# The routed experts' gate and up products as three products of split operands, and gathers that skip unused places

## The edit

The gate and up weights and the transposed rows are split into a high part (ScalarE, rounded to float32r) and a low part (VectorE, the difference), and each float32 matmul becomes three float32r ones. The wait that frees a gate or up buffer becomes the wait for its low part. Gathers get a bound, so that places with no token move no data; the row buffers are cleared once. ScalarE now works one block ahead.

```diff
-                                sp.wait_ge(y_ready if k == 2 else gu_ready, it * U + (j - 1))
+                                if k == 2:
+                                    sp.wait_ge(y_ready, it * U + (j - 1))
+                                else:
+                                    sp.wait_ge(glo_ready, it * (2 * U) + (2 * (j - 2) + k + 1))
...
-                    pool.indirect_dma_start(rows[:, r, :], None, sc["h2"], bass.IndirectOffsetOnAxis(ap=index[:, r, 0:1], axis=0)).then_inc(rows_in[r], 16)
+                    pool.indirect_dma_start(rows[:, r, :], None, sc["h2"], bass.IndirectOffsetOnAxis(ap=index[:, r, 0:1], axis=0),
+                                            bounds_check=T - 1, oob_is_err=False).then_inc(rows_in[r], 16)
...
                     for k in range(2):
-                        pe.wait_ge(w_in[k][r], it * (U * 8) + 16 * (j // 2 + 1))
+                        pe.wait_ge(glo_ready, it * (2 * U) + (2 * j + k + 1))
                         for f in range(NF):
-                            wv = w[:, r, k, :].rearrange("p (c q f) -> p c f q", c=KC, f=NF)
+                            n = 0
                             for c in range(KC):
-                                last = pe.matmul(pG[:, k, f * BLK:(f + 1) * BLK], wv[:, c, f, :], xT[:, r, c, :], start=(c == 0), stop=(c == KC - 1))
+                                for wt, xt in ((ghi, xhi), (ghi, xlo), (glo, xhi)):
+                                    last = pe.matmul(pG[:, k, f * BLK:(f + 1) * BLK], wt[:, r, k, f, c, :], xt[:, r, c, :],
+                                                     start=(n == 0), stop=(n == 3 * KC - 1))
+                                    n += 1
...
+                def gu_high(it, j, k):
+                    r = j % 2
+                    act.wait_ge(w_in[k][r], it * (U * 8) + 16 * (j // 2 + 1))
+                    if seen(it, j, 2):
+                        act.wait_ge(gu_ready, it * U + (j - 1))
+                    act.activation(ghi[:, r, k, :, :, :], w[:, r, k, :].rearrange("p (c q f) -> p f c q", c=KC, f=NF), ACT.Copy).then_inc(ghi_ready, 1)
...
                 def body(it, which):     # ScalarE
                     for j in range(U):
+                        if which != "last" or j < U - 1:
+                            gu_high(it, j + 1, 0)
+                            rows_high(it, j + 1, 0)
+                            gu_high(it, j + 1, 1)
+                            rows_high(it, j + 1, 1)
+                            rows_high(it, j + 1, 2)
                         w_high(it, j)
                         gate(it, j)
                         hid_high(it, j)
...
+                def gu_low(it, j, k):
+                    r = j % 2
+                    dve.wait_ge(ghi_ready, it * (2 * U) + (2 * j + k + 1))
+                    if seen(it, j, 2):
+                        dve.wait_ge(gu_ready, it * U + (j - 1))
+                    dve.tensor_tensor(glo[:, r, k, :, :, :], w[:, r, k, :].rearrange("p (c q f) -> p f c q", c=KC, f=NF),
+                                      ghi[:, r, k, :, :, :].bitcast(F32), ALU.subtract).then_inc(glo_ready, 1)
...
                 def body(it, which):     # VectorE
                     for j in range(U):
-                        ahead = which != "last" or j < U - 1
-                        if ahead:
-                            take_rows(it, j + 1, 0)
+                        if which != "last" or j < U - 1:
+                            gu_low(it, j + 1, 0)
+                            rows_low(it, j + 1, 0)
+                            gu_low(it, j + 1, 1)
+                            rows_low(it, j + 1, 1)
+                            rows_low(it, j + 1, 2)
+                        gate(it, j)
                         w_low(it, j)
-                        if ahead:
-                            take_rows(it, j + 1, 1)
-                            take_rows(it, j + 1, 2)
-                        gate(it, j)
```

More of the change, by code:

```diff
@@ L1996, in phase_experts @@
         tail = sb("rows_tail", [P, 2, QW])
-        xT = sb("xT", [P, 2, KC, BLK])
+        ghi = sb("w_gu_hi", [P, 2, 2, NF, KC, P], F32R)
+        glo = sb("w_gu_lo", [P, 2, 2, NF, KC, P], F32R)
+        xhi = sb("xT_hi", [P, 2, KC, BLK], F32R)
+        xlo = sb("xT_lo", [P, 2, KC, BLK], F32R)
         silu = sb("silu_e", [P, NF, BLK])
@@ L2010, in phase_experts @@
         y_out = sem("e_y_out")
+        rows_clear = sem("e_rows_clear")
         index_ready = sem("e_index_ready")
@@ L2013, in phase_experts @@
         x_psum = sem("e_x_psum")
-        xT_ready = sem("e_xT_ready")
+        xhi_ready = sem("e_xhi_ready")
+        xlo_ready = sem("e_xlo_ready")
+        ghi_ready = sem("e_ghi_ready")
+        glo_ready = sem("e_glo_ready")
         whi_ready = sem("e_whi_ready")
@@ L2058, in gather @@
                     pool.nop(nofuse=True)
-                    pool.indirect_dma_start(rows[:, r, :], None, sc["h2"], bass.IndirectOffsetOnAxis(ap=index[:, r, 0:1], axis=0)).then_inc(rows_in[r], 16)
-                    pool.indirect_dma_start(tail[:, r, :], None, h2_quarters, bass.IndirectOffsetOnAxis(ap=index[:, r, 1:2], axis=0)).then_inc(rows_in[r], 16)
+                    pool.indirect_dma_start(rows[:, r, :], None, sc["h2"], bass.IndirectOffsetOnAxis(ap=index[:, r, 0:1], axis=0),
+                                            bounds_check=T - 1, oob_is_err=False).then_inc(rows_in[r], 16)
+                    pool.indirect_dma_start(tail[:, r, :], None, h2_quarters, bass.IndirectOffsetOnAxis(ap=index[:, r, 1:2], axis=0),
+                                            bounds_check=QT * T - 1, oob_is_err=False).then_inc(rows_in[r], 16)
                 def aim(it, j):
@@ L2084, in body @@
                             scatter(old, j)
+                pool.memset(rows[:, :, :], 0.0).then_inc(rows_clear, 1)
+                pool.memset(tail[:, :, :], 0.0).then_inc(rows_clear, 1)
+                pool.wait_ge(rows_clear, 2)
                 for it in range(LAG):
@@ L2104, in turn_rows @@
                     if seen(it, j, 1):
-                        pe.wait_ge(xT_ready, it * (3 * U) + (3 * (j - 1) + q + 1))
+                        pe.wait_ge(xlo_ready, it * (3 * U) + (3 * (j - 1) + q + 1))
                     if q < 2:
@@ L2116, in gate_up @@
                     r = j % 2
-                    pe.wait_ge(xT_ready, it * (3 * U) + (3 * j + 3))
+                    pe.wait_ge(xlo_ready, it * (3 * U) + (3 * j + 3))
                     if seen(it, j, 1):
@@ L2166, in _, with rows_high @@
             def _(act):
+                def gu_high(it, j, k):
[4 more added lines that the diff above has]
+                    act.activation(ghi[:, r, k, :, :, :], w[:, r, k, :].rearrange("p (c q f) -> p f c q", c=KC, f=NF), ACT.Copy).then_inc(ghi_ready, 1)
+                def rows_high(it, j, q):
+                    r = j % 2
+                    act.wait_ge(x_psum, it * (3 * U) + (3 * j + q + 1))
+                    if seen(it, j, 2):
+                        act.wait_ge(gu_ready, it * U + (j - 1))
+                    if q < 2:
+                        act.activation(xhi[:, r, 4 * q:4 * q + 4, :P], pX[:, q, :].rearrange("p (c t) -> p c t", t=P), ACT.Copy).then_inc(xhi_ready, 1)
+                    else:
+                        act.activation(xhi[:, r, :, P:].rearrange("p (q c) t -> p q c t", c=JC),
+                                       pX[:, q, :JC * P].rearrange("p (c q t) -> p q c t", c=JC, q=QT), ACT.Copy).then_inc(xhi_ready, 1)
                 def w_high(it, j):
@@ L2200, in body @@
                             put(it, j - 1)
+                for k in range(2):
+                    gu_high(0, 0, k)
+                for q in range(3):
+                    rows_high(0, 0, q)
                 body(0, "first")
                 last = load_last(act)
-                with act.Fori(1, last + 1) as it:
+                with act.Fori(1, last) as it:
                     body(it, "middle")
+                body(last, "last")
                 put(last, U - 1)
@@ L2208, in _, with rows_low @@
             def _(dve):
-                def take_rows(it, j, q):
+                def gu_low(it, j, k):
                     r = j % 2
-                    dve.wait_ge(x_psum, it * (3 * U) + (3 * j + q + 1))
+                    dve.wait_ge(ghi_ready, it * (2 * U) + (2 * j + k + 1))
+                    if seen(it, j, 2):
+                        dve.wait_ge(gu_ready, it * U + (j - 1))
+                    dve.tensor_tensor(glo[:, r, k, :, :, :], w[:, r, k, :].rearrange("p (c q f) -> p f c q", c=KC, f=NF),
+                                      ghi[:, r, k, :, :, :].bitcast(F32), ALU.subtract).then_inc(glo_ready, 1)
+                def rows_low(it, j, q):
+                    r = j % 2
+                    dve.wait_ge(xhi_ready, it * (3 * U) + (3 * j + q + 1))
                     if seen(it, j, 2):
@@ L2214, in take_rows @@
                     if q < 2:
```

(23 more changed lines are left out.)

## The computation

```python
def swiglu(x, wg, wu, wd):
    return (jax.nn.silu(x @ wg) * (x @ wu)) @ wd

def expert_block(args):
    tok, e = args
    return swiglu(h_pad[tok], w_e_gate[e], w_e_up[e], w_e_down[e])   # 1024 -> 256 -> 1024, float32

ys = lax.map(expert_block, (row_tok.reshape(n_blocks, blk), block_e)).reshape(n_rows, D)
out = jnp.zeros((M + 1, D), ys.dtype).at[row_tok].add(ys * row_w[:, None])
```

## Baseline

| what | value |
| --- | --- |
| time, median of 3 runs | 2530.42 us (2527.05 to 2532.04) |
| profiled execution, its own time / its span | 2531.82 us / 2529.5 us |
| 1900 to 2100 us, inside the experts' stage: TensorE busy | 200.00 of 200 us |
| same stretch: VectorE, ScalarE, GpSimd busy | 66.98, 62.65, 100.74 us |
| same stretch: granted clock, DMA share, GB/s | 1.00, 1.01, 323 |
| two successive issues of the down weights | 2009.38 and 2023.19 us |

### Profiler output for the unedited kernel

The page is one execution under the profiler, slowest core; times in us unless marked ns, Lnnn a source line. Parts: engine busy times, 40 slices in busy tenths (PEclk is TensorE's granted clock), DMA queues, the critical chain, the costliest instruction groups (busy, mean ns, idle before and its releaser), DMA issues. The chain is left out here.

```text
span 2529.5 us, 35814 instructions
## 1 busy us (share of the span) xinstructions
PE 2214.5 (88%) x13110; PEld 1727.8 (68%) x13110; DVE 1008.6 (40%) x1700; ACT 684.7 (27%) x1156; POOL 831.7 (33%) x770
## 2 busy tenths in 40 slices
PE   7999799559299997999799790999999999999994
PEld 6766677358144446988544450989898898988983
DVE  4377688565544442111022450333333333333331
ACT  6221122126154542111011100223332333323321
POOL 2123333100055550111000055345454555545442
PEclk9999899779599998999899795999999999999997
DMA  6577710322435428893322141899999999999996
GB/s 207 171 246 232 229 34 5 129 85 84 156 111 159 145 67 282 275 291 100 116 100 84 57 133 69 300 313 330 319 324 322 320 328 318 323 323 324 323 315 174
DMA packets 181265, 520.07 MB, mean 206 GB/s; under 512 B 22542, under 2 KB 78304, under 8 KB 154728
## 3 DMA queue, kind: packets, MB, share of 16 engines
q1 hardware_dynamic: 136816, 372.51, 42.9%
q0 software_dynamic: 33984, 86.60, 13.7%
q10 hardware_dynamic: 10368, 59.73, 7.2%
HBM read 442.32 MB, written 124.65 MB: 224 GB/s over the span
## 5 line engine op out<-in xcount | busy, mean ns | idle before, releaser
L2125 PE MATMUL pG_e<-xT,w_e 128*128 128x160 f32 x4224 | 627.8, 302 | 2.0 <-issue 1.3
L2125 PEld LDWEIGHTS pG_e<-xT,w_e 128*128 128x128 f32 x4224 | 587.2, 197 | 29.0 <-issue 27.9
L2225 DVE TENSOR_TENSOR w_e_lo<-w_e,w_e_hi 128x2048 fp32r<-128x2048 f32 x66 | 151.3, 2293 | 335.1 <-ACT w_e_hi L2172 335.1
L546 PE MATMUL pP<-wring,hT_hi 128*128 128x512 f32 (+2 forms) x576 | 231.3, 402 | 24.2 <-POOL wring L330 23.0
L547 PE MATMUL pP<-wring,hT_hi 128*128 128x512 f32 (+2 forms) x576 | 225.1, 391 | 0.0
L548 PE MATMUL pP<-wring,hT_lo 128*128 128x512 f32 (+2 forms) x576 | 224.8, 390 | 0.0
L2074 POOL DMA_INDIRECT x_scratch<-y_e,target x66 | 106.7, 1617 | 336.0 <-ACT y_tail L2192 336.0
L2172 ACT ACTIVATE w_e_hi<-w_e 128x2048 fp32r<-128x2048 f32 x66 | 126.1, 1911 | 327.4 <-DMA w_e<-in_w_e_down 327.4
L2215 DVE COPY xT<-pX 128x512 f32<-128x512 f32 x132 | 90.8, 688 | 233.0 <-PE pX L2109 232.9
L330 POOL TENSOR_TENSOR wring<-turned,wring 128x512 fp32r<-128x512 f32 (+1 forms) x64 | 101.9, 1630 | 221.7 <-ACT wring L364 221.6
L546 PEld LDWEIGHTS pP<-wring,hT_hi 128*128 128x128 f32 (+1 forms) x576 | 106.0, 184 | 59.8 <-POOL wring L330 24.5
(11 more groups left out here) (269 smaller groups left out, 3705.8 us busy)
## 6 DMA issues: line engine op xcount, KB each, us to landing
w_e<-in_w_e_gate SPq DMA_DIRECT2D x66, 1024.0 KB, 8.4
w_e<-in_w_e_up SPq DMA_DIRECT2D x66, 1024.0 KB, 12.8
w_e<-in_w_e_down SPq DMA_DIRECT2D x66, 1024.0 KB, 6.7
turned<-in_cache_sb_kv SPq DMA_DIRECT2D x128, 256.0 KB, 3.4
vbuf<-in_cache_sb_kv SPq DMA_DIRECT2D x128, 256.0 KB, 3.0
out<-in_cache_win_kv ACTq DMA_DIRECT2D x8, 4094.0 KB
turned<-in_w_in ACTq DMA_DIRECT2D x56, 256.0 KB, 6.0
turned<-in_w_in SPq DMA_DIRECT2D x16, 512.0 KB, 8.9
```

What stands on the lines that cost most here:

```text
L546: pe.matmul(pP[:m, i % 4, :w], hi, w_hi(u), start=(c == 0), stop=False)
L2125: last = pe.matmul(pG[:, k, f * BLK:(f + 1) * BLK], wv[:, c, f, :], xT[:, r, c, :], start=(c == 0), stop=(c == KC - 1))
L2225: dve.tensor_tensor(wlo[:, r, :], w[:, r, 2, :], whi[:, r, :].bitcast(F32), ALU.subtract).then_inc(wlo_ready, 1)
```

## On the chip

Slower: a run takes 26.6% more time than it did.

The changed kernel takes 3201.02 us (median of 8 runs, 3199.09 to 3204.37) against 2528.98 us before: a ratio of 1.2657, 95% interval 1.2643 to 1.2671, or 672 us more. The profiled execution took 3200.34 us, its span 3198.5 us.

What follows compares the result with a forecast made beforehand. TensorE bounds the experts' stage, with DMA nearly full; late weights and preparation behind them make two blocks 12.3 + 6.3 + 15.8 = 34.4 us, about 210 us more over 66 blocks: 2735 us, between 2640 and 2840.

Steps and rivals of the forecast that it cites:

- The passes: Experts' stage, TensorE: 96 single gate and up passes at 0.11 us, 10.6 us; about 15.8 us a block, 2 us more.
- The wait: Experts' stage: up weights land in 12.3 us, then 6.3 us of preparation and 15.8 us of TensorE; two blocks 34.4 us.
- the 6.3 us: ScalarE and VectorE work after the up weights land: splitting them, rows' copies, down weights' high part and the gate.
- The step from there to the time: From 17.2 us a block: 3.2 us more over 66 blocks, about 210 us, giving 2735 us.
- The gathers: Experts' stage, DMA: skipped gathers save about 3% of the bytes, which changes little.
- The other side: Faster, 6%: weight loads hide at 81 ns a pass, loads land within 8 us; 13 us a block, 2475 us.

## Looking back

### Why the prediction went the right way and missed the size

The forecast was 2735 us, 2640 to 2840; measured were 3201.02 us. The direction was right, and the two costs that it priced were near; a third, the largest, it didn't have.

**The passes.** The change turns the 32 gate and up matmuls of a block, recorded as 64 passes, into 96. The forecast put such a pass, 160 columns with its own weight load, at 110 ns, and a block's work on TensorE at 15.8 us in place of 13.8. In the changed kernel a pass takes 0.11 us at full clock, and with the gate and up loads issued a block earlier, so that TensorE never waits, a block takes 15.74 us. So 96 passes at 0.11 us took the place of 64 at 0.135 us (2.16 us for 16). A pass of one column took the same 0.11 us in the kernel before, which points to the weight load, and not the 160 columns, as what sets the pace. The Trainium skill, "TensorE: Matmul & The Clock Gate", section "LDWEIGHTS (loading the stationary operand)", makes a load's time its columns divided by 1.2 GHz, which gives an estimate of 107 ns for 128. The trace agrees with its 0.11 us at full clock; at half clock a pass took 0.21 us.

**The wait.** The forecast had the next gate product (a block's gate and up passes) wait for the up weights and for 6.3 us of ScalarE and VectorE behind them, 34.4 us for two blocks. The mechanism was right but for one term: the 6.3 us held the high part of the down weights, which ran on ScalarE beside the path that ended last. That path, the up weights' high part, their low part, the rows' low parts and hid_e (VectorE's step behind the silu), took 5.9 us. That the 6.3 us came near is luck in part. What the sum left out, though the text told it, are the 2 us between the end of the wait for the down product and the issue of the up weights: from that end the weights took 14.3 us and the work behind them 5.9 us, which with 15.7 us for the passes gives 35.9 us. In a run in which 20 unused matmuls filled TensorE's pause in every second block, so that the clock stayed up, two blocks took 36.4 us and the kernel 2827.86 us, still inside the range forecast.

The step from there to the time has a slip, too: 34.4 us for two blocks is 17.2 us each, and 17.2 less 13.81 is 3.4 us a block and not 3.2, so by its own terms the forecast would have been about 2754 us and not 2735.

**The clock: the step that failed.** The forecast priced every pass at full clock, the level of the stage before (1.00), and had no term for a clock that falls. It saw that TensorE would wait a few microseconds in a cycle of two blocks and counted only the wait. The main cause of the measured time is what that wait does: TensorE stands still for about 4 us in every second block, the clock falls from 2.4 to 1.2 GHz within it, and the gate product that follows takes 22.5 us in place of 11.5. The clock didn't rise during those 160-column passes; it rose in the down product behind them. With the pause filled by 20 unused matmuls the clock stayed at 1.00, and the kernel was 373 us faster than the changed kernel, with work added. With the same matmuls put behind the pause the clock fell but was back before the gate product, and the kernel was 168 us faster. With the loads issued a block earlier there was no pause, the same passes ran at 1.00, and the kernel took 2678.87 us, 522 us less. The Trainium skill, same page, section "HAM oscillation — how this bites in real kernels", tells of a loop in which a wait for data between tiles lets the gate close, so that the next tile starts cold; the trace agrees, with a granted clock of 0.50 behind the pause of 4.40 us.

**The sum over 33 pairs of blocks.** Two blocks took 27.6 us before. In the cycle read from the trace the passes add 2 x (15.74 - 13.81) = 3.9 us, the pause 4.4 us, the half clock (22.5 - 11.5) + (5.3 - 4.2) = 12.1 us: 48.0 us, where 47.9 are measured. Over the stage the passes make 66 x 1.93 = 127 us. The pauses make 131 us, by the profile's count of 32 with 4.1 us on average. The half clock makes 32 x 12.1 = 387 us behind the pauses and about 20 us at the start of the stage, where the first two gate products run at half clock too; these 20 us are read from the run with the loads issued earlier. That is 665 of the 672 us measured, six tenths of it clock.

**The gathers.** The forecast gave them next to nothing. With the bounded gathers alone the kernel took 2529.66 us against 2528.22, with 9.4 MB less moved: no difference.

**The other side.** The forecast's way to a faster kernel was expert weights that land within 8 us, and passes of 81 ns that hide TensorE's own weight loads. Neither came: the up weights take 11.7 us to land, and no run shows a 160-column pass below 0.11 us.

### What to carry to other kernels

A wait that is put in front of TensorE is to be priced twice: its own length, and the clock that may fall in it, by what runs next. Here a pause cost 4.1 us of waiting and 12.1 us of clock with the split passes behind it; with float32 passes behind it, in the kernel before with a pause put in, it cost 3.6 and about 2.5. Look at the windows on both sides of a pause, not at the mean granted clock or the mean time of a pass, both of which mix two levels here. Where operands get a new preparation step, issue their loads earlier to make room for it: here the order of three loads was worth 522 us.

### What the runs showed of the hardware that was not expected

A TensorE that is busy without a gap can stay at 1.2 GHz: 22.5 us of 160-column float32r passes ran at a granted clock of 0.50, and in the run with the loads issued earlier the first 46 us of them did, with one gap of 1.1 us. The same passes, once at 1.00, stayed there to the end of the stage. With float32 passes in their place, in the kernel before with a pause of 3.88 us put in, the clock was back within 6 us of their start. What of a pass makes the difference, these runs don't settle; the type alone is not it, since the clock rose during the float32r passes of 512 columns in the down product.
